# Hymba step: the sample tile's input projection moved into the first normalisation in fp32, and the scan's tables built beside the conditioning

### What does this kernel compute?

```python
shift1, scale1, gate1, shift2, scale2, gate2 = split(silu(c) @ w_ada + b_ada, 6)  # conditioning, 2048 x 12288
h = rms_norm(x, norm1_g) * (1 + scale1) + shift1
q, k, v, q_idx, k_idx, w_idx, u = split(h @ w_in)      # w_in: 2048 x 3664
a = attend(...)        # indexer scores, top-k keys, attention over the chosen keys
s = s5_mixer(u, ...)   # complex diagonal scan; its tables come from ssm_A, ssm_B, ssm_C, ssm_log_dt alone
mix = concat(rms_norm(a, attn_out_g), rms_norm(glu(s), ssm_out_g)) @ w_out
x = x + gate1 * mix
h2 = rms_norm(x, norm2_g) * (1 + scale2) + shift2
x = x + gate2 * peer(h2)   # product-key expert retrieval, by far the longest part
```

### Which lines change?

- `Conditioning` becomes a subclass of the new `RowProduct`, which does the same for any weight matrix: 32 rows in each quarter of the array, four quarters side by side, fp32 without rounding. The bias is optional; the number of k-slices in a piece (`KP`), the columns of a quarter (`CH`), the buffers and the issuing engine are parameters. Without a bias the last slice of a group frees its buffer only after `summed`.
- `norm_modulate` "norm1" takes the sample tile first and gets a `RowProduct` "ins" on w_in: 2 groups of 4 x 458 columns, 32 pieces of one k-slice (128 x 1832, 0.94 MB), 3 buffers, **issued from POOL** after the sample's x has landed. `hS` is the turned sample tile in fp32 (high part plus rest), padded to 32 columns. PE's order becomes: transposes of the sample tile, of prompt tile 0, 8 of the 32 slices, tile 1, 8 slices, tile 2, 8 slices, tile 3, 8 slices. The stage "ins" goes away. In both normalisations the modulation rows are loaded and used in two parts.
- `ssm_prepare` moves into the block of "ada1": its loads are issued **from POOL** in place of SP, and PE does its first three transposes, then 26 of the 32 slices of the conditioning, then the transposes of B and C, then the last 6 slices. `turn_rows` "turnu" moves into the gather block, registered last there.
- `turn_rows` "turna" moves into the block of `ssm_sample`, registered between PE's first and second part of it and ahead of its DVE and ACT parts; `h` gets a second buffer.
- "ada4" loads pieces of 1 MB in place of 2 MB (`KP` 1). The tables are kept in SBUF from the start.
- `out_project`: PE waits for the quarter of `mix` that a piece needs.

```diff
+class RowProduct:
 ...
-            sp.dma_start(self.w[b][:, :, :], self.w_ada[:, e * self.KP:(e + 1) * self.KP, cols]).then_inc(self.w_loaded[b], 16)
+            eng.dma_start(self.w[b][:, :, :], self.w_view[:, e * self.KP:(e + 1) * self.KP, cols]).then_inc(self.w_loaded[b], 16)
 ...
+            if k == KD - 1:
                 ins.then_inc(self.summed, 1)
+                if self.bias is None:
+                    pe.wait_ge(self.summed, g + 1)
+                    pe.sem_inc(self.w_used, 1)
 ...
 norm_modulate
+    order = list(range(len(TILES)))
+    if sample is not None:
+        order = order[-1:] + order[:-1]
 ...
+            ins = sample(ctx, hS)
+            SHARE = KD * ins.count // NP_TILES
+        amps = (NB, P) if sample is not None else (P, NB)
 ...
         def _(pool):
+            if sample is not None:
+                pool.memset(hS[:, :, :], 0.0).then_inc(hS_cleared, 1)
+                pool.wait_ge(x_loaded[0], 16)
+                ins.load(pool)
 ...
+            dve.wait_ge(m_loaded[0], 48)
+            amplify(amps[0])
+            for m, t in enumerate(order):
+                if m == (1 if sample is not None else 0):
+                    dve.wait_ge(m_loaded[1], 32)
+                    amplify(amps[1])
 ...
+                if sample is not None and m == 0:
+                    rests(0)
+                    dve.wait_ge(rest_ready, 4)
+                    dve.wait_ge(hS_cleared, 1)
+                    nc.vector.tensor_tensor(hS[:, :, 0:NB], hT[:, 0, :, SEQ:NT].bitcast(F32), hT[:, 1, :, SEQ:NT].bitcast(F32),
+                                            ALU.add).then_inc(hS_ready, 1)
+                elif m >= 1 and not (sample is not None and m == 1):
+                    rests(m - 1)
 ...
+                if sample is not None and m >= 3:
+                    ins.store(act, m - 3)
 ...
+                if sample is not None and m >= 2:
+                    if m == 2:
+                        pe.wait_ge(hS_ready, 1)
+                    ins.multiply(pe, (m - 2) * SHARE, SHARE)
+                pe.wait_ge(h_ready, m + 1)
 ...
+            if sample is not None:
+                ins.multiply(pe, 3 * SHARE, SHARE)
 ...
 turn_rows
-        h = st.sb("h", [P, W])
+        h = [st.sb(f"h{b}", [P, W]) for b in range(2)]
-                if t >= 1:
-                    dve.wait_ge(turned, Q * t)
+                if t >= 2:
+                    dve.wait_ge(turned, Q * (t - 1))
 ...
 ssm_prepare
-        @block.sync
-        def _(sp):
+        @block.gpsimd
+        def _(pool):
             for j, x in enumerate(("ssm_A_re", "ssm_A_im")):
-                sp.dma_start(rows[:, j, :], a[x].rearrange("(t g) p -> t (g p)", g=2)).then_inc(a_loaded, 16)
+                pool.dma_start(rows[:, j, :], a[x].rearrange("(t g) p -> t (g p)", g=2)).then_inc(a_loaded, 16)
 ...
             last.then_inc(cols_turned, 1)
+            fill(pe, 0, 26)
             pe.wait_ge(bb_ready, 1)
 ...
                 last.then_inc(c_turned, 1)
+            fill(pe, 26, None)
 ...
 ssm_sample, after PE's turning of the state and its input products
+        beside()
+
+        @block.tensor
+        def _(pe):
             pe.wait_ge(h_ready, 1)
 ...
 out_project
-            pe.wait_ge(mix_ready, 4)
             with pe.Fori(0, CHUNKS) as c:
                 for m in range(PIECES):
                     b = m % NSPLIT
+                    pe.wait_ge(mix_ready, m * KP // Q + 1)
 ...
 build
-        Conditioning.whole(nc, None, a, "ada1", 0, 2, 4, cT, m_rows, ones)
+        with Together(nc) as both:
+            Conditioning.whole(nc, both, a, "ada1", 0, 2, 4, cT, m_rows, ones,
+                               beside=lambda fill: ssm_prepare(nc, a, tables, ident, both, fill))
 ...
-            norm_modulate(nc, "norm1", x_rows, a["norm1_g"], m_rows, 0, D, hT, None, ident)
-
-            project_rows(nc, "ins", hT, a["w_in"], proj, IN_COLS // 8, TILES[NP_TILES:])
+            norm_modulate(nc, "norm1", x_rows, a["norm1_g"], m_rows, 0, D, hT, None, ident,
+                          lambda c, hS: RowProduct(nc, c, "ins", a["w_in"], None, IN_COLS // 8, 0, 2, 3, 1, hS, proj[SEQ:NT, :], NB, ones))
 ...
+                turn_rows(nc, "turnu", proj[:, U_OFF:IN_COLS], tables["uT"], ident, together=both)
 ...
+                ssm_sample(nc, a, kept, hn, ident, both,
+                           lambda: turn_rows(nc, "turna", attn_rows, mixT, ident, a["attn_out_g"], together=both))
```

More of the change, by code:

```diff
@@ L233, in __init__, with load @@
         self.row_stored = [st.sem(f"row_stored{b}") for b in range(2)]
-        self.w_ada = a["w_ada"].rearrange("(k p) n -> p k n", p=P)
-        self.b_ada = a["b_ada"].rearrange("(q n) -> q n", n=self.CH)
-    def load(self, sp):
+        self.w_view = w.rearrange("(k p) n -> p k n", p=P)
+        self.bias = None
+        if bias is not None:
+            self.bias = [st.sb(f"bias{b}", [P, CH]) for b in range(2)]
+            self.bias_loaded = [st.sem(f"bias_loaded{b}") for b in range(2)]
+            self.bias_view = bias.rearrange("(q n) -> q n", n=CH)
+    def load(self, eng):
         per = KD // self.KP
@@ L281, in store @@
         act.wait_ge(self.summed, g + 1)
[L282 removed]
+        self.nc.scalar.copy(self.row[g % 2][:, :], self.ps[g % 2][:, 0:self.CH]).then_inc(self.row_ready, 1)
         act.wait_ge(self.row_ready, g + 1)
@@ L292, in stored, with __init__, whole @@
             act.wait_ge(self.row_stored[b], 16 * self.QUADS * ((self.count - b + 1) // 2))
+class Conditioning(RowProduct):
+    def __init__(self, nc, ctx, a, name, g0, g1, nbuf, cT, m_rows, ones, KP=2):
+        super().__init__(nc, ctx, name, a["w_ada"], a["b_ada"], 512, g0, g1, nbuf, KP, cT, m_rows, NC9, ones)
     @classmethod
-    def whole(cls, nc, together, *args):
+    def whole(cls, nc, together, *args, beside=None):
         with memory(together) as ctx:
@@ L299, in whole, with fill @@
             block = block_of(nc, ctx, together)
+            def fill(pe, first, steps):
+                ada.multiply(pe, first, KD * ada.count if steps is None else steps)
             @block.sync
@@ L303, in _ @@
                 ada.load(sp)
-            @block.tensor
-            def _(pe):
-                ada.multiply(pe, 0, KD * ada.count)
+            if beside is None:
+                @block.tensor
+                def _(pe):
+                    fill(pe, 0, None)
+            else:
+                beside(fill)
             @block.scalar
@@ L329, in norm_modulate @@
         ps = st.ps("ps", [P, 4, 512])
-        m_loaded = st.sem("m_loaded")
+        m_loaded = [st.sem(f"m_loaded{b}") for b in range(2)]
         x_loaded = [st.sem(f"x_loaded{b}") for b in range(2)]
@@ L1673, in _, with ssm_sample @@
             ada.stored(act)
-def ssm_sample(nc, a, kept, hn, ident):
+def ssm_sample(nc, a, kept, hn, ident, together, beside):
     uT, sT, ab, bbT, cT = (kept[x] for x in ("uT", "sT", "ab", "bbT", "cT"))
-    with ExitStack() as ctx:
+    with memory(together) as ctx:
         st = Stage(nc, ctx, "sstep")
@@ L2933, in beside @@
                     project_rows(nc, "inp", hT, a["w_in"], proj, IN_COLS // 8, TILES[:NP_TILES], both, sets=1)
-                    Conditioning.whole(nc, both, a, "ada4", 2, 4, 3, cT, m_rows, ones)
+                    Conditioning.whole(nc, both, a, "ada4", 2, 4, 3, cT, m_rows, ones, 1)
                 sample_select(nc, score_rows, pos_rows, both, beside)
+        tables["uT"] = right(nc, ssm, "uT", [P, SW // P, NT])
         with ExitStack() as ctx:
@@ L2948, in build @@
             mixT = ctx.enter_context(nc.sbuf_tensor("mixT", [P, KD, NT], F32))
[L2949 to L2961 removed]
+            kept = tables
+            kept["sT"] = right(nc, ssm, "sT", [P, SW // P, NT])
+            hlast = right(nc, ssm, "hlast", [P, 2, ST])
+            ssm_scan(nc, kept, hlast, ident, modulation)
+            hn = right(nc, ssm, "ssm_new", [P, 2, ST, NB])
+            with Together(nc) as both:
+                ssm_sample(nc, a, kept, hn, ident, both,
+                           lambda: turn_rows(nc, "turna", attn_rows, mixT, ident, a["attn_out_g"], together=both))
+            with Together(nc) as both:
+                ssm_leave(nc, hn, hlast, (re_p, im_p), (re_s, im_s), ident, both)
+                glu_norm(nc, a, kept["sT"], mixT, ones, both)
+            ssm.close()
             out_project(nc, a, mixT, m_rows, x2_rows)
```

173 lines of the change are left out of this document (84 added, 89 removed).

### Where does the old version spend its time?

One profiled execution on the slowest core, in us unless ns is written; L12 is line 12 of the kernel. 1 busy time (PEld: TensorE's weight loads), 2 busy tenths in 40 slices (PEclk: granted clock), 3 DMA queues, 4 the chain that ended last, 5 costly groups with the idle time before them and its releaser, 6 DMA issues. The chain is left out here.

```text
span 4715.1 us, 47048 instructions
## 1 busy us (share of the span) xinstructions
PE 3580.2 (76%) x14828; PEld 2362.3 (50%) x14828; DVE 3041.9 (65%) x4263; ACT 540.8 (11%) x974; POOL 1380.9 (29%) x1096
## 2 busy tenths in 40 slices
PE   4578995155399878948977676667799999999992
PEld 0257881133233355738966554223466666666660
DVE  0737999566677522147968896777766565566665
ACT  0432220122100022112211111000000000000000
POOL 0003440500066303313224442444332222222222
PEclk7778997567699988969988998888899999999996
DMA  8553346300222113242269999999999999999987
GB/s 333 175 163 103 115 150 248 94 9 9 64 97 105 57 61 121 94 154 72 75 242 404 422 422 377 398 404 390 407 390 377 378 376 356 363 375 371 377 325 278
DMA packets 304980, 1147.20 MB, mean 243 GB/s; under 512 B 43705, under 2 KB 116969, under 8 KB 202569
## 3 DMA queue, kind: packets, MB, share of 16 engines
q1 hardware_dynamic: 214298, 532.53, 31.2%
q0 software_dynamic: 81760, 572.78, 30.4%
q10 hardware_dynamic: 8800, 40.34, 2.3%
HBM read 1102.58 MB, written 47.17 MB: 244 GB/s over the span
## 5 line engine op out<-in xcount | busy, mean ns | idle before, releaser
L2633 PE MATMUL peer_ps_y<-peer_v,peer_w 128*128 128x512 f32 x2048 | 911.9, 607 | 224.9 <-DVE peer_w L2703 193.0
L2633 PEld LDWEIGHTS peer_ps_y<-peer_v,peer_w 128*128 128x128 f32 x2048 | 396.1, 195 | 731.3 <-issue 731.3
L2730 DVE SCALAR_TENSOR_TENSOR peer_acc<-peer_ring,peer_weight,peer_acc 128x2048 f32<-128x2048 f32 x256 | 601.4, 2349 | 97.6 <-DVE peer_acc L2713 65.1
L2646 PE MATMUL peer_ps_d<-dense_hT,peer_u 128*128 128x256 f32 x2688 | 583.6, 379 | 0.0
L2646 PEld LDWEIGHTS peer_ps_d<-dense_hT,peer_u 128*128 128x128 f32 x2688 | 510.9, 190 | 78.2 <-issue 10.0
L2613 POOL DMA_INDIRECT peer_ring<-in_peer_v,peer_place x256 | 319.5, 1248 | 127.2 <-POOL peer_place L2609 68.9
L488 PE MATMUL inp_ps<-inp_w,hT 128*128 128x458 f32 x1536 | 323.3, 372 | 22.8 <-POOL inp_w L469 17.0
L2728 DVE CUSTOM_DVE_ANT_0 peer_ring<-peer_ring,peer_h 128x2048 f32<-128x2048 f32 x128 | 293.4, 2292 | 59.4 <-DVE peer_acc L2713 32.7
L2609 POOL COPY peer_place<-experts 128x3 int32 (+2 forms) x129 | 25.7, 199 | 1030.4 <-DVEq L2732 993.8
L2713 DVE TENSOR_TENSOR peer_acc<-peer_acc,peer_ps_y 128x512 f32<-128x512 f32 x256 | 176.0, 688 | 231.9 <-PE peer_ps_y L2633 157.3
L488 PEld LDWEIGHTS inp_ps<-inp_w,hT 128*128 128x128 f32 x1536 | 290.5, 190 | 55.3 <-issue 25.3
(11 more groups left out here) (405 smaller groups left out, 4598.1 us busy)
## 6 DMA issues: line engine op xcount, KB each, us to landing
peer_v<-in_peer_v SPq DMA_DIRECT2D x128, 1024.0 KB, 8.6
ada_w<-in_w_ada SPq DMA_DIRECT2D x48, 2048.0 KB, 15.0
peer_u<-in_peer_u_tiles SPq DMA_DIRECT2D x84, 1024.0 KB, 9.6
dgate_u<-in_peer_u_tiles SPq DMA_DIRECT2D x32, 1024.0 KB
ins_raw<-in_w_in SPq DMA_DIRECT2D x64, 458.0 KB, 4.4
inp_raw<-in_w_in SPq DMA_DIRECT2D x64, 458.0 KB, 3.6
outp_raw<-in_w_out SPq DMA_DIRECT2D x32, 512.0 KB, 3.6
route_raw<-in_peer_w_q SPq DMA_DIRECT2D x32, 512.0 KB, 3.4
```

The costliest lines, as they stand in the source:

```text
L2633: last = nc.tensor.matmul(ps_y[q % 2 * DENSE + t][:, :], w[:, e, t * P:(t + 1) * P], v[q][:, e, :], start=(e == 0), stop=(e == FOUR - 1))
L2646: last = nc.tensor.matmul(ps_d[e % 2][:, 0:DT], u[e][:, k, :], hT[:, k, :], start=(k == 0), stop=(k == KD - 1))
L2730: own(V.scalar_tensor_tensor(out=acc[:, t, :], in0=ring[r][:, :], scalar=weight[:, t, bass.ds(i * SHARE + n, 1)], in1=acc[:, t, :], op0=AL ...
```

### How fast was the old version?

| | us |
|---|---|
| median of 3 runs | 4728.16 |
| the 3 runs | 4716.52, 4728.16, 11612.24 |
| the profiled execution | 4716.87 |
| its span, first to last instruction | 4715.1 |

### Did it help?

New time over old: 0.9738, so faster.

The changed kernel takes 4591.81 us (median of 4 runs, 4590.53 to 4602.55), the kernel before 4722.34 in the same comparison: ratio 0.9738, 95% interval [0.9722, 0.9754], so faster by 2.6%. One run of the kernel before took 11612.24 us and is left out of the ratio as a slow one, so the ratio isn't the quotient of the medians. The forecast was 4573 with a range of 4548 to 4628. The profiled execution is the longest of the four, 4602.55 us with a span of 4600.7, against 4716.87 and 4715.1 before: 114.4 us less span where the sum of the forecast had 144. By the two medians the gain is 130.5, and 124.7 when the long run is left out of the median before (4716.52).

What follows compares the result with a forecast made beforehand. Engines meet after each stage, so stages add up; merged stages' length and the conditioning's full DMA engines decide. Terms -73 + 9 - 65 + 0 - 13 - 2 = -144 against 4716.87 us give 4573, range 4548 to 4628.

Steps and rivals of the forecast that it cites:

- The table stage: Table preparation between attention and scan: its 65.3 us stage goes, its work moving beside the conditioning, -65 us.
- the joint stage: Attention norm inside the sample step: 46.5 us where 59.35 were, -13 us (-14 to -10).
- packets: Rival in the conditioning: POOL making descriptors for small table packets costs time from 5.7 ns each; up to 4820, chance 0.15.
- no issue was held up: Rival in the normalisation: DVE's work holds up POOL's issues of weight pieces, 15 us more, 4588; chance 0.12.
- pieces overlap: Rival in the sample projection: the three buffers don't overlap, 148 us more, 4721, no change; chance 0.04.
- the forecast's ends: Whole kernel: the terms' low and high ends together, -160 (4557) and -123 (4594).
- both large terms: Sample projection inside first normalisation, -73 us (-78 to -61); table loads beside the conditioning, +9 (0 to +13).
- a buffer's round: Sample projection: issue, landing and slice take 5.8 to 7.5 us, over three buffers 1.9 to 2.5 per piece; 2.4 taken.
- the forecast's upper bound: Sample projection: a slice on PE takes 0.9 us for 458 columns, up to twice that at the lower clock.
- The bound of 126 us: First normalisation with sample projection, unfavourable end: 2.5 us a piece, x loads 5, transposes' breaks 5; -61 us.
- this adds +9: Conditioning: table loads need DMA time, against 3 us that the conditioning's stream leaves idle; +9 us.
- The upper bound, +13 "if none" fits: Conditioning: table loads add +13 us if none of them fits into gaps of the stream.

Runs made afterwards that it cites:

- e1: The changed kernel with five buffers in place of three for the pieces of the sample projection: 4568.44 us, ratio 0.9687.
- e5: The changed kernel with five buffers and PE's sample-projection slices begun ahead of prompt tile 0: 4557.96 us, ratio 0.9663.
- e9: The changed kernel with five buffers, slices begun ahead of prompt tile 0, and ssm_C loaded once: 4557.76 us, ratio 0.9669.
- e10: The changed kernel with four buffers in place of three for the sample projection's pieces: normalisation stage 114.7 us, no ratio given.
- e7: The changed kernel with the scan's table loads issued from SP ahead of the conditioning's pieces, not from POOL: last slice delayed the same to 0.2 us, no ratio given.

### Why was the prediction right, and where its sizes were off?

**Direction, range and most terms held.** The table stage (-65.3, forecast -65), the joint stage (-14.0, -13), the output projection (-2.5 with its neighbour, -2), "turnu" (0), "ada4" and the second normalisation (within 0.3) came out as worked out. The three rivals are gone: packets cost POOL 0.43 ns a run and not 5.7 or more, no issue was held up, and pieces overlap.

That the time also lies inside the forecast's ends (4557 to 4594) is in part luck. Against 4716.87, from which the forecast counts, 4591.81 is a gain of 125 where the ends were 123 and 160. In the profiled execution both large terms lie beyond their unfavourable bounds (-57 beyond -61, +14.0 beyond +13); in five other executions the normalisation took 124 to 129 us (-58 to -63), about that bound.

**Sample projection: the buffer's round.** The step "a buffer's round ... 4.4 to 5.2 to land ... over three buffers 1.9 to 2.5 per piece. I take 2.4" is the mis-sized one. The landing times were those of transfers elsewhere in the kernel, while the DMA engines were a third busy (a window of the kernel before, over the loads of `route_u`; 0.37 over the stores of `scratch_h`):

```profile
2288.00:2407.00 119.00, 116.05 (x710) 106.88 (x709) 102.12 (x443) 13.30 (x34) 11.87 (x8) 1.00 0.34 113
```

In a stream of its own kind a piece shares the engines with the others under way and lands in 7.0. With 0.53 for the issue and 1.75 for a slice, most of which ran at the lower level as the forecast's upper bound had it, the round is above 9 us, and a third of it 3.1, near the 2.99 found. 28 pieces x (2.99 - 2.4) = 16.5 us, the whole miss of this stage in the profiled execution; in the five others of the same stage (124.0 to 129.4) it is 10 to 15. The bound of 126 us (its terms add up to 127) was built on the same landing times and so lay too low. Five buffers give the 2.4 that was taken for three, four the stage that was forecast.

**Conditioning: the idle DMA time.** The size of the loads, 15 - 2.6 = 12.4 us of full engines from the earlier trace rows, was right: the last piece came 12.6 us later. But "against the 3 us that the conditioning's stream leaves idle this adds +9" failed in the subtraction. The stream left nothing idle before its last piece. Two windows of the kernel before:

```profile
60.00:90.00 30.00, 15.58 (x96) 3.06 (x96) 0.00 (x0) 0.00 (x0) 0.00 (x0) 0.79 1.01 421
60.00:95.00 35.00, 18.89 (x120) 3.62 (x120) 0.00 (x0) 0.00 (x0) 0.00 (x0) 0.80 0.89 371
```

The share is 1.01 up to 90 us; the 0.96 and 398 of the earlier trace rows come from the last 5 us of that window, in which the last piece lands and nothing follows it. The upper bound, +13 "if none" fits, was the right one. The remaining 1.5 is the last slice at the lower clock level (3.40 us in place of 1.92), which no term had; in three other executions the slice took 1.92 again and the stage 102.8 to 102.9.

**What the change didn't cause.** The profiled execution is 10.7 us above the median of the changed kernel. Sample scores (+3.1) and attention (+6.0) have the same instructions as before; over the twelve profiles of changed kernels the attention stage takes 265 to 277 us and the scores 90 to 101, on both sides of the 268.4 and 98.4 before. What sets the granted clock in a given execution was not tried and stays open; whether the scores gain because PE was busier right before them, as the short times of e1 (92.6) and e5 (90.1) could suggest, is contradicted by e9 (101.1) and e10 (101.2).

### What carries over to other kernels?

A landing time read where the DMA engines were a third busy doesn't size a stream: count how many pieces must be under way until the DMA engines are full (here five of 0.94 MB; four gave 93% of that rate, three 80 to 85%), and take landing as it is with that many. Before a mean DMA share below 1 is read as room for more, look where in the window the idle time lies. Loads put beside a full stream cost their bytes at its rate and, here, 0.55 to 0.6 ns for each run of 64 or 256 B: count the runs, and load nothing twice. Where such loads can be seen without the stream, the time for which they keep the engines busy is the price: 12.4 us in the earlier trace rows, 12.6 beside the stream.

### What was not expected of the hardware?

The delay that the short runs cause is the same whether POOL issues them beside the stream or SP ahead of it, though the records look quite different. DMA page of 10 to 114 us, changed kernel (from POOL) and e7 (from SP):

```profile
DMA packets 5124, 35.38 MB, mean 340 GB/s; under 512 B 528, under 2 KB 560, under 8 KB 1024
```
```profile
DMA packets 18114, 35.63 MB, mean 343 GB/s; under 512 B 13840, under 2 KB 13904, under 8 KB 13984
```

From SP the runs show as 13,840 small packets, from POOL as a few hundred, and the last piece of the stream is late by the same 12.6 to 12.8 us. A count of packets, as in the earlier trace rows, is thus no measure of what POOL's loads will cost. Nor does the DMA share tell a full stream from one slowed by short runs: in the changed kernel it is 1 at 236 GB/s as at 422.
